# Where modulation units 13, 14 and 15 are summed, and how the query squares are added up

### What is the reference?

```python
mod_all = jnp.einsum('bd,lde->lbe', jax.nn.silu(c), ada_w) + ada_b[:, None, :]
for i in range(DEPTH):                       # DEPTH = 2
    shift1, scale1, gate1, shift2, scale2, gate2 = jnp.split(mod_all[i][:, None, :], 6, axis=-1)
    h = rms_norm(x, norm1_g[i]) * (1 + scale1) + shift1
    if i % N_MIXERS == 0:
        y = mla_mixer(h, ...)                # q = rms_norm(q, qk_q_g) per head, then rope and attention
    else:
        y = conformer_conv_mixer(h, ...)
    x = x + gate1 * y
    h = rms_norm(x, norm2_g[i]) * (1 + scale2) + shift2
    gates = route(h, router_w, router_bias)
    x = x + gate2 * moe_ffn(h, gates, ...)
return x
```

### What does the change do?

Unit 13's products move from behind attention to ahead of it, units 14 and 15 join the TensorE group of the first routing, and the query squares are summed with the head on the partition, in four column groups, so that their roots have to be transposed.

```diff
-ADA_GROUPS = ((0, 4), (4, 12), (12, 16), (16, 18), (18, 22), (22, 24))
+ADA_GROUPS = ((0, 4), (4, 12), (12, 14), (14, 18), (18, 22), (22, 24))
 ADA_ON_DVE = (1, 2)
@@ release_order
-                     (("uq", 1), 13), (("wo", 0), 15), (("wo", 1), 16)):
+                     (("uq", 1), 13), (("wo", 0), 14), (("wo", 1), 14)):
@@ TensorE: q_sum_of, interleaved with the query projections, is replaced
-                    mm(PS[:, 5, t * HEADS:(t + 1) * HEADS], sq_rope[:, i, t * P:(t + 1) * P],
-                       con_("psel", HEADS, HEADS * i), start=(t == i == 0), stop=False)
-                    ins = mm(PS[:, 5, t * HEADS + i:t * HEADS + i + 1], sq[:, i, t * P:(t + 1) * P], ones[:, 0:1],
-                             start=False, stop=(i == HEADS - 1 and t == 1))
+            def q_rope_sums():
+                for j in range(2):
+                    for g in range(4):
+                        h = g + 4 * j
+                        mm(PS[BLK * g:BLK * g + BLK, 5, 0:T], sel_q[:, h % 2, j, :], sq_rope[:, h // 2, :], start=(j == 0),
+                           stop=False)
+            def q_head_sums(j):
+                pe.wait_ge(item_stored, 17 + 2 * j)
+                for g in range(4):
+                    ins = mm(PS[BLK * g:BLK * g + BLK, 5, 0:T], sel_k[:, j, :], sq[:, g + 4 * j, :], start=False,
+                             stop=(j == 1))
+            def q_turn_roots():
+                pe.wait_ge(q_root, 1)
+                for t in range(NT):
+                    ins = tr(PS[:, 5, T + t * P:T + (t + 1) * P], root[:, t * P:(t + 1) * P], ident)
+                ins.then_inc(q_turned, 1)
@@ project
-                        if mx == 0:
-                            ada_sum(15)
@@ TensorE, mixer0
-                queries(1, q_sums("rope", range(PAIRS)))
+                queries(1)
                 q_turns()
+                q_rope_sums()
                 ada_sum(10)
-                queries(2, q_sums("head", (0, 1, 2, 3)))
+                queries(2)
+                q_head_sums(0)
                 ada_sum(11)
-                queries(3, q_sums("head", (4, 5)))
+                queries(3)
                 for h in range(3):
                     attn_scores(h)
                     if h == 0:
-                        for x in q_sums("head", (6, 7)):
-                            q_sum_of(*x)
+                        q_head_sums(1)
+                    if h == 1:
+                        q_turn_roots()
@@
                     if h == 6:
                         ada_sum(12)
+                        ada_sum(13)
@@
                     project(0, i, oT, oh_ready)
-                    if i < 2:
-                        ada_sum(13 + i)
@@ TensorE, route
-                ada((16, 22)[l])
+                for a in ((14, 15, 16), (22,))[l]:
+                    ada(a)
@@ ScalarE
-                root_of(root[:, 0:NT * HEADS], PS[:, 5, 0:NT * HEADS], QK).then_inc(q_root, 1)
+                root_of(root[:, 0:T], PS[:, 5, 0:T], QK).then_inc(q_root, 1)
@@ VectorE, add_projected
-                    if mx == 0 and k in (2, 4):
-                        ada_products(13 + k // 2)
@@ VectorE, query_scales
-                dve.wait_ge(q_root, 1)
-                v.reciprocal(rstd[:, 0:NT * HEADS], root[:, 0:NT * HEADS]).then_inc(q_recip, 1)
+                dve.wait_ge(q_turned, 1)
+                for j in range(2):
+                    ins = v.reciprocal(scales[:, :, j, :], roots[:, :, :, j])
+                ins.then_inc(q_recip, 1)
@@ VectorE, mixer0
                 ada_products(12)
+                ada_products(13)
                 query_scales()
@@
-                ada_products(13)
                 add_projected(0, 0)
```

More of the change, by code:

```diff
@@ L25 @@
 from contextlib import ExitStack
-from itertools import islice
 import concourse.bass as bass
@@ L212, in build @@
         sel_k, sel_pe = sb("sel_head", [P, 2, BLK]), sb("sel_rope", [P, BLK])
+        sel_q = sb("sel_query_rope", [P, 2, 2, BLK])
         half_ident = sb("half_ident", [P, HALF])
@@ L306, in build @@
         k_sum, k_root, k_recip, bc_done, bc_used, sel_heads = sems("k_sum k_root k_recip bc_done bc_used sel_heads")
-        q_sum, q_root, q_recip, rq_ready, q_rot, q_ready = sems("q_sum q_root q_recip rq_ready q_rot q_ready")
+        q_sum, q_root, q_turned, q_recip, rq_ready, q_rot, q_ready = sems(
+            "q_sum q_root q_turned q_recip rq_ready q_rot q_ready")
         s_done, s_masked, s_max, p_exp, p_ready, pt_done, pt_stored, o_done, oh_ready = sems(
@@ L621, in keys_values, with queries @@
                     ins.then_inc(item_done, 1)
-            def queries(i, sums=()):
-                sums = iter(sums)
+            def queries(i):
                 u, half = ("uq", i // 2), i % 2
@@ L637, in queries @@
                                  stop=(k == KQ - 1))
-                        if a or i == 2:
-                            for x in islice(sums, 1 + (i < 3)):
-                                q_sum_of(*x)
                 ins.then_inc(item_done, 1)
@@ L678, in q_turns @@
                     ins.then_inc(q_rot, 1)
[L680 to L685, removed]
-                    mm(PS[:, 5, t * HEADS:(t + 1) * HEADS], sq_rope[:, i, t * P:(t + 1) * P],
-                       con_("psel", HEADS, HEADS * i), start=(t == i == 0), stop=False)
-                else:
-                    pe.wait_ge(item_stored, 16 + i // 2)
-                    ins = mm(PS[:, 5, t * HEADS + i:t * HEADS + i + 1], sq[:, i, t * P:(t + 1) * P], ones[:, 0:1],
-                             start=False, stop=(i == HEADS - 1 and t == 1))
[L692 to L696, removed]
+            def q_rope_sums():
+                pe.wait_ge(bc_used, 4)
+                pe.wait_ge(item_stored, 15)
+                pe.wait_ge(sel_heads, 11)
+                for j in range(2):
[8 more added lines that the diff above has]
+                             stop=(j == 1))
+                if j:
+                    ins.then_inc(q_sum, 1)
+            def q_turn_roots():
[3 more added lines that the diff above has]
+                ins.then_inc(q_turned, 1)
             def attn_scores(h):
@@ L1218, in _ @@
                 nc.gpsimd.memset(sel_pe[0:ROPE, j:j + 1], 1.0).then_inc(sel_heads, 1)
+            nc.gpsimd.memset(sel_q[:], 0.0).then_inc(sel_heads, 1)
+            pool.wait_ge(sel_heads, 7)
+            for j in range(2):
+                for a in range(2):
+                    nc.gpsimd.memset(sel_q[ROPE * a:ROPE * a + ROPE, a, j, j:j + 1], 1.0).then_inc(sel_heads, 1)
+                    pool.wait_ge(sel_heads, 8 + 2 * j + a)
             pool.wait_ge(con_in, 16)
@@ L1413, in query_scales @@
             def query_scales():
-                dve.wait_ge(q_root, 1)
-                v.reciprocal(rstd[:, 0:NT * HEADS], root[:, 0:NT * HEADS]).then_inc(q_recip, 1)
+                dve.wait_ge(q_turned, 1)
+                roots = PS[:, 5, T:2 * T].rearrange("p (t g c) -> p t g c", t=NT, c=BLK)
+                scales = rstd[:, 0:NT * HEADS].rearrange("p (t j g) -> p t j g", t=NT, j=2)
+                for j in range(2):
+                    ins = v.reciprocal(scales[:, :, j, :], roots[:, :, :, j])
+                ins.then_inc(q_recip, 1)
                 dve.wait_ge(q_recip, 1)
```

### What did one profiled run look like?

One profiled execution on the slowest core, in us unless ns is written; L12 is line 12 of the kernel. 1 busy time (PEld: TensorE's weight loads), 2 busy tenths in 40 slices (PEclk: granted clock), 3 DMA queues, 4 the chain that ended last, 5 costly groups with the idle time before them and its releaser, 6 DMA issues.

```text
span 874.9 us, 25576 instructions
## 1 busy us (share of the span) xinstructions
PE 755.0 (86%) x11317; PEld 591.1 (68%) x11317; DVE 334.5 (38%) x918; ACT 199.4 (23%) x404; POOL 2.0 (0%) x17
## 2 busy tenths in 40 slices
PE   3899999979897998576998999999797899878775
PEld 3487796768565776354776788768585688656553
DVE  0379683633631221101223499931451122211112
ACT  2223113401422121010222554050242122111100
POOL 0000000000000000000000000000000000000000
PEclk9999996979899999979999899998899999998978
DMA  9999996046679999999999680085559997999995
GB/s 354 378 392 389 387 387 256 11 165 227 271 291 416 423 419 421 419 418 424 417 389 369 216 290 1 2 329 248 193 196 422 422 418 308 423 418 423 414 424 227
DMA packets 70671, 284.25 MB, mean 325 GB/s; under 512 B 3520, under 2 KB 11840, under 8 KB 62016
## 3 DMA queue, kind: packets, MB, share of 16 engines
q1 hardware_dynamic: 70592, 283.05, 82.1%
HBM read 281.99 MB, written 1.05 MB: 324 GB/s over the span
## 4 chain that ended last, share of the span: by engine, by line
PE 71%; DMA 21%; issue 3%; DVE 2%; SPq 2%; ACT 1%; DVEq 0%
PE ps L975 15%; PE ps L992 8%; DMA ring<-w_down 7%; PE ps L779 7%; DMA ring<-w_up 7%; PE ps L865 6%; PE ps L956 5%; DMA ring<-w_gate 4%; PE ps L636 4%; PE ps L563 3%; DMA ring<-w_dqkv 2%; PE ps L845 2%; PE ps L985 2%; PE ps L920 2%; PE ps L491 2%
## 5 line engine op out<-in xcount | busy, mean ns | idle before, releaser
L975 PE MATMUL ps<-ring,work 128*32 128x128 f32 x4992 | 166.6, 288 | 52.9 <-issue 22.5
L975 PEld LDWEIGHTS ps<-ring,work 128*32 128x32 f32 x4992 | 150.9, 116 | 70.3 <-issue 50.9
L1756 DVE TENSOR_TENSOR work<-ps,work 128x128 f32<-128x128 f32 x47 | 13.7, 292 | 226.3 <-PE ps L975 226.3
L1200 ACT ACTIVATE work<-ps 128x128 f32<-128x128 f32 x47 | 13.0, 277 | 366.9 <-PE ps L975 366.9
L992 PE MATMUL ps<-ring,work 128*32 128x256 f32 x992 | 64.2, 396 | 5.8 <-DMA ring<-w_down 4.0
L956 PE MATMUL ps<-work 32*128 32x256 f32 x816 | 63.2, 424 | 5.0 <-issue 2.0
L1200 ACT ACT_TABLE_LOAD x47 | 60.3, 1283 | 0.9
L1497 DVE SCALAR_TENSOR_TENSOR work<-work,vecs 128x256 f32<-128x256 f32 x142 | 59.5, 480 | 0.8
L865 PE MATMUL ps<-hT,ring 128*128 128x256 f32 x256 | 56.1, 380 | 0.0
L865 PEld LDWEIGHTS ps<-hT,ring 128*128 128x128 f32 x256 | 48.4, 190 | 8.7 <-issue 2.2
L992 PEld LDWEIGHTS ps<-ring,work 128*32 128x32 f32 x992 | 36.6, 114 | 23.6 <-DMA ring<-w_down 4.8
(11 more groups left out here) (286 smaller groups left out, 905.2 us busy)
## 6 DMA issues: line engine op xcount, KB each, us to landing
ring<-w_gate SPq DMA_DIRECT2D x32, 2048.0 KB, 26.5
ring<-ada_w SPq DMA_DIRECT2D x24, 2048.0 KB, 16.4
ring<-w_up SPq DMA_DIRECT2D x22, 2048.0 KB, 27.4
ring<-w_down SPq DMA_DIRECT2D x22, 2048.0 KB, 29.0
expert_slots<-w_up SPq DMA_DIRECT2D x10, 2048.0 KB, 29.6
expert_slots<-w_down SPq DMA_DIRECT2D x10, 2048.0 KB, 30.9
ring<-pw SPq DMA_DIRECT2D x8, 1024.0 KB, 14.2
ring<-w_uq SPq DMA_DIRECT2D x3, 1536.0 KB, 18.5
```

The lines of the kernel that those rows point to most:

```text
L975: ins = mm(PS[BLK * q:BLK * q + BLK, i, 0:P], hgb[:, k, :], w[:, k, q * P:(q + 1) * P], start=(k == 0), stop=(k == KD - 1))
L1200: A(sg, PS[:, 0, 0:P], ACT.Silu).then_inc(silu_done[l], 1)
```

### How long did it take before?

| what | value |
| --- | --- |
| time, median of 3 (lowest to highest) | 876.28 us (876.06 to 876.82) |
| the profiled execution: time, span | 876.71 us, 874.9 us |
| mean granted TensorE clock | 0.931 |
| PE busy | 755.0 us (86%) |
| DVE busy | 334.5 us (38%) |
| ACT busy | 199.4 us (23%) |
| HBM read | 281.99 MB, 324 GB/s over the span |
| chain that ended last, by engine | PE 71%, DMA 21%, issue 3%, DVE 2% |

### What happened to the run time?

Change in run time: -0.54%.

The changed kernel takes 872.29 us (median of 20 runs, 869.55 to 878.24) against 879.38 us for the kernel before, run beside it (20 runs, the three of the first measurement among them, 871.42 to 888.22). The ratio is 0.9946, 95% interval 0.9923 to 0.9968: faster by about 4.7 us, and certainly by less than the 14 us that were forecast. The two medians lie 7.1 us apart; the ratio leaves disturbed runs out, and so lies nearer to one. A second set (12 runs of the change, 17 of before) gave 871.39 us against 879.9 us, ratio 0.9925, interval 0.9888 to 0.9962.

The account below looks back on a forecast made before the run. From the query projections to layer 0's routing, TensorE was taken to hold almost the whole chain of waits. 11.2 + 2.5 + 1 - 0.8 gave about 14 us saved: 862.5 us forecast, range 857.5 to 868.5 us.

Parts of the forecast that it names:

- The wait, the sums and the clock behind it: Between the query projections: removing TensorE's wait, unit 14's and 15's sums there and the low clock saves 6.1 + 1.9 + 2.4 + 0.8 us.
- Query sums and attention's clock: At attention's start: 32 wider passes replace 48, 2.1 us less, mostly eaten by transposed roots; clock may return 2 to 4 us; counted 2.5 us.
- Unit 13's sum in attention: In attention: unit 13's products fit ahead before VectorE is needed, and its sum costs 0.8 us.
- The routing: Layer 0 routing: units 14 and 15, 1.92 us each, fit in TensorE's 3.82 us idle; clock may stay up, perhaps 1 us.
- The gain reaches the end: Expert stage: its steady transfers start only after the gather, seven units already fetched, so the gain was expected at the end.

### Why was the prediction too large?

**The main cause of the measured gain is the wait between the output projections.** The kernel before idled TensorE 6.09 us there, until VectorE had unit 14's products, and ran the next matmuls at a low clock. With only VectorE's products moved one place forward, TensorE's sums of units 13 and 14 moved along with them and all of its work kept, the time was 871.3 against 879.7 us (ratio 0.991, interval 0.988 to 0.9939), as fast as the whole change. With the whole change and a wait of 6.64 us put back in that place it was 881.9 us, and all of the gain was gone. Eight traces were taken: two of each kernel, and one each of four kernels in between (the units moved alone, the new query sums alone, VectorE's order alone, the change with the wait put back). From the first to the last projection pass the four traces with the wait took 45.9, 46.8, 46.1 and 45.1 us, the four without it 37.9, 36.5, 35.4 and 36.6 us: 9.4 us less on average.

Point by point, as the prediction had it:

- **The wait, the sums and the clock behind it, 11.2 us in the projections.** The mechanism was right, and it was sized too high: 9.4 us on average, 9.2 us by the two traces of each kernel (46.4 to 37.2 us). The 11.2 us were 6.1 us of idle time, 1.9 and 0.8 us for the sums of units 14 and 15, and 2.4 us for the clock behind the wait. Unit 13's sum left this stretch as well (0.95 us). The idle time and the three sums alone come to some 9.5 us, so on balance nothing is left of the 2.4 us for the clock. In the changed kernel the clock was low at other places of the stretch: the 96 passes of the first three projections took 21.7 and 22.0 us in its two traces, against 20.9 us in the kernel with the units moved and the old query sums, and the first 16 passes of the fourth projection took 6.52 and 5.06 us, against 3.70 us at the full clock. That last one is not of the change's making: in the second trace of the kernel before the same 16 passes took 5.39 us. TensorE was busy all through ahead of them; what brought the clock down there was not tried.
- **Query sums and attention's clock, 2.5 us gained. This is the step that failed.** It said that TensorE at a low clock held attention's start, and that wider sums might keep the clock up. They did not keep it up: from 144 to 153 us the granted clock was 0.62 in all four traces with the new sums. Nor was the low clock a fixed property of the old ones: it was 0.50 in three traces with them and 1.00 in the fourth, the second trace of the kernel before. And with the new sums came a new wait: TensorE idles 2.46 us for the first softmax, whose scales now wait for the turned roots, where the trace with the full clock had 0.54 us. With the new sums alone the kernel took 879.3 against 879.7 us, ratio 1.0001 (from 3.1 us faster to 3.2 us slower): no gain, though the interval just reaches the 2.5 us. From the key sums (which stand ahead of everything that the change touches) to the first projection pass the four traces with the old sums took 82.0, 74.8, 84.5 and 83.5 us, the four with the new ones 80.5, 80.4, 78.9 and 80.5 us: 1.1 us less on average, far inside the spread of the old.
- **Unit 13's sum in attention, 0.8 us lost.** This was counted on one side only. The sum takes 1.03 us in attention now, but it took 0.95 us between the projections before, so moving it costs about nothing.
- **The routing, 1 us gained, units 14 and 15 for nothing.** They cost nothing, as said: the idle time before the first matmul on the picks fell from 3.82 to 0.38 us and VectorE still came last. The microsecond is about there too: that stretch took 25.7 and 26.5 us before, 26.0 and 24.5 us after, 0.8 us less on average. But it is not the time of the unit behind the picks: this took 1.92 us in one trace of the change and 3.38 us in the other, and the wait for VectorE behind it was 1.86 and 0.40 us, so that the gather started at the same distance both times.
- **The gain reaches the end.** This held in the main. With a wait of 6.64 us put back into the change the first expert block starts 7.1 and 10.1 us later than in the two traces of the change, counted from the key sums; at the end it is 9.6 us by the medians and 5.4 us by the ratios to the kernel before, so whether the expert stages give some of it back isn't shown. From the first expert block to the end the eight traces lie between 631.7 and 638.9 us, the two of before at 633.0 and 636.6 us and the two of the change at 635.9 and 636.0 us.

Together, by the means of the two traces of each kernel: the projections gave 9.2 us where 11.2 us were forecast; the stretch from the key sums to the first projection took 2.0 us more, where 1.7 us less were forecast (the 2.5 us less the 0.8 us); the stretch behind the projections gave 0.8 us of the 1 us. That is 8.0 us up to the first expert block (150.9 to 142.9 us). The rest of the kernel took 1.1 us more, which leaves 6.9 us of the 14 us. The two medians lie 7.1 us apart, the ratio says 4.7 us (2.8 to 6.8), and the second set's ratio 6.6 us (3.3 to 9.9). The 2.0 us hang on the one trace with attention at the full clock; against the other trace of the kernel before the change is 1.6 us faster there. So how the shortfall splits between attention and the expert stages is open.

The clock's part read with the Trainium skill: the page "TensorE: Matmul & The Clock Gate", section "What's actually happening", says that the clock has two levels, that the low one is the default and activity releases it, and that one kernel shows a different number of slow matmuls at its start from run to run. The traces agree as far as they reach: the granted clock is 0.5 or 1.0 (1.2 or 2.4 GHz) in nearly every window of 2 us, it was low behind the wait of 6 us in all four traces that have one, and the same kernel had attention at 0.50 once and at 1.00 once. So here the low stretch behind the long wait could be counted on, and the one that stood in a busy stretch of a single trace could not.

### What carries over to other kernels?

When two engines share a side job, look for the place where the one waits for the other and move the order first: one place forward in VectorE's program, with the two sums that follow it, was worth as much as the whole rewrite. Take a second trace before a low clock enters the sum as a gain, above all where no idle time stands in front of it; and even behind a wait that goes away, ask whether the clock will be low elsewhere instead. A reduction made wider for TensorE may lengthen the path to the engine that waits for it: here 2 us of matmuls were saved, and the idle time ahead of the first softmax grew from 0.54 to 2.46 us.

### What did the runs show of the hardware?

- The granted clock of TensorE differs between two executions of one program at the same place: 0.50 and 1.00 from 144 to 153 us in the kernel before. In the first trace it fell to 0.5 behind 139.4 us, and the timeline shows TensorE without a break for some 35 us before, so the fall needs no idle time that the profile shows.
- A wait of 2.46 us was followed by a low clock in all four traces that have it. The waits of 3.8 us in the routing were followed by one in all four traces that have them: a unit of 16 passes took 3.64 us there. Where the wait was 0.4 us it took 1.92 us in three traces, and 3.38 us in the fourth.
- A low clock that stands behind no idle time comes and goes: the first 16 passes of the fourth projection took 3.70 us in three of the eight traces and 5.06 to 6.52 us in five, with both of these in the two traces of the kernel before (3.70 and 5.39 us).
- The kernel before took 876.06 to 876.82 us in its first three runs, and 871.42 to 888.22 us in 20. Three runs that agree within 0.1% were no measure of its spread.
